# Value products with the probabilities stationary and 64 columns of V moving, in a sparse-attention encoder step

## Chip, cores and metric

The kernel runs on the 8 cores of one Trainium2 chip, as one launch. The metric is the device time of the slowest core in microseconds. Each core takes 128 of the 1024 prompt positions and 4 of the 32 new positions; the cores exchange nothing.

## What is computed

One layer of an encoder step: norm, one input projection, two mixers beside each other (sparse attention with 8 heads of 64, and a gated unit), an output projection with residual, a norm, a SwiGLU FFN with residual, and a last norm. An indexer picks 256 keys for each query. The attention, cut to what the change touches:

```python
logits = jnp.einsum('bthd,btkhd->bthk', q, kg).astype(jnp.float32) * (HEAD_DIM ** -0.5)
logits = jnp.where(valid[:, :, None, :], logits, -jnp.inf)
p = jax.nn.softmax(logits, axis=-1)
attn = jnp.einsum('bthk,btkhd->bthd', p.astype(v.dtype), vg)
h = x + jnp.concatenate([attn, sgu], axis=-1) @ w_out
y = h + (jax.nn.silu(hn @ w_gate) * (hn @ w_up)) @ w_down
```

The kernel gathers nothing: it computes all 1024 logits of a query and adds a mask of very negative numbers.

## The kernel before

All engines run an order written out by hand, and semaphores join them. Every fp32 operand of a large product is split into two fp16 parts, high and low (suffixes `h` and `l`), after a scaling by `WS` = 64 or `XS` = 8. A product is then three fp16 products, high by high, high by low, low by high: `three(out, stationary high, stationary low, moving high, moving low)`. ScalarE makes the high part (a copy to fp16), VectorE or GpSimd the low part (value minus high). A line of the helper `three` (L610 to L612) therefore stands for most products.

The weights come in pieces of 128x1024, through 13 raw buffers that SyncE's queue fills and 7 split buffers `wh`, `wl`: `w_high` (ScalarE, L984) and `w_low` (VectorE, L1254). A raw buffer is loaded again when `w_low` has read it, a split buffer is written again when TensorE has used it.

The stage of the heads comes after the input projection, the search for the keys and the decode part. For each head h:

- `qk(h)`, TensorE: the 128x1024 scores into two PSUM banks; stationary are the queries, 6 products of 512 columns.
- `peak(h + 1)`, VectorE (L1402): adds the mask, takes the maximum, writes the result to `LP[h % 3]`, a ring of three buffers in the region `rn`. Index 0 is the decode part, so the index of a head is one higher.
- `exp(h + 1)`, ScalarE (L1176): exponential in place, with the sum of a row in `rsum`.
- `invert(h + 1)`, VectorE (L1408): the reciprocal of the sum, `rinv`.
- GpSimd (L597): multiplies the row by `rinv` and by 64 and signals `p_ready`.
- `turn(2 + 2 * h)` and `turn(3 + 2 * h)`, TensorE (L848): each transposes four blocks of 128x128 into bank 4 or 5. Such a set of four is a group; groups 0 and 1 belong to the decode part.
- `group_high(g)`, ScalarE (L1193), and `group_low(g)`, VectorE (L1428): the two fp16 parts `PTh`, `PTl` of a group, four buffers each.
- `pv(h)`, TensorE: 24 products into bank 6 (heads 0 to 3) or 7 (heads 4 to 7). Stationary are the 128 columns of V that belong to a pair of heads, moving are the 128 queries, so the result has the features of the pair on its 128 partitions, of which 64 are the head's own.
- `head_outputs(half)`, ScalarE (L1200) and VectorE (L1435): the split of four heads' outputs into `mixh`, `mixl`, in the layout in which the output projection moves them: features on partitions.

In the loop, each engine has the steps of several heads interleaved. TensorE's round h is `turn(2 + 2 * h)`, `qk(h + 2)`, `turn(3 + 2 * h)`, `pv(h - 1)`; ScalarE's is the two high halves and `exp(h + 3)`; VectorE's is a low half, `peak(h + 3)`, the other low half, `invert(h + 3)`.

Behind the loop the output projection runs over eight pieces (`out_piece`, 24 products of 132 columns each, and `last_out_pieces` for the last two together). The pieces of the gated unit come first. The norm follows (L931 is its first product), then the FFN with 66 pieces of weights.

## Time and profile before

| | us |
|---|---|
| median of 3 runs | 406.24 (405.08 to 426.63) |
| profiled execution | 393.1 |
| its span, core 7 | 391.3 |
| spans of the cores | 387.7 to 391.3 |
| TensorE busy, of the span | 339.9 (87%) |
| VectorE busy | 287.6 (73%) |
| ScalarE busy | 247.9 (63%) |
| GpSimd busy | 122.3 (31%) |

The profiled execution is one run, read on its slowest core; a row of the trace has the start of an instruction from the start of the span. Matmuls are pipelined: the duration of one is its latency, and what a stream of them costs is the distance between their starts. Several instructions of one form may be merged into a row with their count (x8). "Idle before" is what the engine waited ahead of the row, and for whom. The granted clock is 1.00 for 2.4 GHz and 0.50 for 1.2 GHz; a value between the two is a mean over a stretch.

### The profile page before, as it was taken

What the parts mean: (1) busy time and instruction counts of PE and PEld (TensorE: products, weight loads), DVE (VectorE), ACT (ScalarE), POOL (GpSimd) and SP (SyncE); (2) the same over time, 40 slices, a digit from 0 to 9 for tenths busy, and PEclk for the clock granted to TensorE, in tenths of its full rate; (3) what the DMA queues carried; (4) which work ended last, traced back from release to release, by engine and by line L of the source; (5) the groups of instructions that cost most, each with busy time, mean ns of one, the idle gap of its engine ahead of it and who ended that gap; (6) DMA issues with size and microseconds to landing.
All of it is one profiled execution on the core that took longest, in us unless ns stands there. A gap on an engine that the chain in (4) does not pass through costs nothing.

```text
span 391.3 us, 8353 instructions; the slowest of 8 cores (387.7 to 391.3 us)
## 1 busy us (share of the span) xinstructions
PE 339.9 (87%) x3321; PEld 233.0 (60%) x3321; DVE 287.6 (73%) x466; ACT 247.9 (63%) x421; POOL 122.3 (31%) x127
## 2 busy tenths in 40 slices
PE   0668994999999999996969699989679999999993
PEld 0226851335444444455434417779669999999993
DVE  1698943657989468889898776766458999979752
ACT  3896223625787468886397676556458888878640
POOL 0003854001767752222436531220243232330000
PEclk9968997899999999997999989999759999999996
DMA  7998699100323021103553417804449999999901
GB/s 170 304 294 256 205 296 292 71 0 2 111 66 108 13 63 54 43 13 97 207 161 109 170 54 248 291 3 145 179 162 255 318 333 338 336 307 325 327 4 55
DMA packets 22591, 66.36 MB, mean 170 GB/s; under 512 B 4264, under 2 KB 6248, under 8 KB 22296
## 3 DMA queue, kind: packets, MB, share of 16 engines
q1 hardware_dynamic: 20904, 64.54, 51.6%
q10 hardware_dynamic: 1456, 0.70, 0.6%
q0 software_dynamic: 192, 0.59, 0.6%
q8 instruction: 26, 0.43, 0.4%
q14 instruction: 13, 0.11, 0.1%
HBM read 64.52 MB, written 1.30 MB: 168 GB/s over the span
## 4 chain that ended last, share of the span: by engine, by line
PE 36%; DVE 21%; issue 18%; ACT 13%; POOL 7%; DMA 3%; SPq 0%; ACTq 0%; POOLq 0%; DVEq 0%
PE PS L610 10%; PE PS L611 10%; PE PS L612 10%; DVE sb_wl L1254 5%; DVE rd L1313 4%; ACT sb_wh L984 3%; DMA rx<-xT 3%; PE PS L825 2%; ACT rd L1076 2%; POOL ring L520 2%; DVE rn L1402 2%; POOL rn L601 1%; DVE rd L1375 1%; DVE rk L416 1%; POOL rk L526 1%
## 5 line engine op out<-in xcount | busy, mean ns | idle before, releaser
L610 PE MATMUL PS<-rn,sb_wh 128*128 128x132 f16 (+2 forms) x744 | 148.8, 243 | 26.4 <-DVE sb_wl L1254 18.6
L611 PE MATMUL PS<-rn,sb_wh 128*128 128x132 f16 (+2 forms) x744 | 148.9, 242 | 0.0
L612 PE MATMUL PS<-rn,sb_wl 128*128 128x132 f16 (+2 forms) x744 | 148.4, 241 | 0.0
L610 PEld LDWEIGHTS PS<-rn,sb_wh 128*128 128x128 f16 x744 | 73.6, 100 | 40.8 <-issue 23.3
L1254 DVE SCALAR_TENSOR_TENSOR sb_wl<-sb_raw,sb_wh 128x1024 f16<-128x1024 f32 x58 | 71.3, 1254 | 17.2 <-ACT sb_wh L984 17.1
L611 PEld LDWEIGHTS PS<-rn,sb_wh 128*128 128x128 f16 x744 | 73.9, 100 | 12.4 <-issue 4.9
L612 PEld LDWEIGHTS PS<-rn,sb_wl 128*128 128x128 f16 x744 | 73.8, 100 | 10.7 <-issue 2.2
L984 ACT ACTIVATE sb_wh<-sb_raw 128x1024 f16<-128x1024 f32 x58 | 59.0, 1046 | 15.0 <-DMA sb_raw<-w 10.5
L1254 DVE SCALAR_TENSOR_TENSOR sb_wl<-rx,sb_wh 128x1024 f16<-128x1024 f32 x41 | 49.1, 1231 | 0.9 <-ACT sb_wh L984 0.8
L1076 ACT ACTIVATE rd<-rs,sb_small 4x1056 f16<-4x1056 f32 x31 | 36.2, 1168 | 18.1 <-DVE sb_small L1321 18.1
L1313 DVE TENSOR_SCALAR_CACHE_REDUCE rd<-rs,sb_small 128x1024 f16<-128x1024 f32 (+1 forms) x33 | 42.1, 1276 | 6.4 <-ACT rs L1125 5.9
L984 ACT ACTIVATE sb_wh<-rx 128x1024 f16<-128x1024 f32 x41 | 41.5, 1048 | 4.0 <-DMA rx<-w 2.3
L610 PE MATMUL PS<-sb_wh,rn 128*128 128x512 f16 (+1 forms) x88 | 33.9, 385 | 0.2 <-DVE sb_wl L1254 0.2
L611 PE MATMUL PS<-sb_wl,rn 128*128 128x512 f16 (+1 forms) x88 | 33.8, 384 | 0.0
L612 PE MATMUL PS<-sb_wh,rn 128*128 128x512 f16 (+1 forms) x88 | 33.6, 382 | 0.0
L604 POOL TENSOR_TENSOR rn<-ru,rn 128x132 f16<-128x132 f32 x22 | 19.1, 869 | 44.4 <-ACT rn L1232 44.4
L520 POOL TENSOR_TENSOR ring<-ring 128x512 f32<-128x512 f32 (+1 forms) x14 | 20.4, 1456 | 38.4 <-DVE ring L1279 37.7
L510 POOL TENSOR_TENSOR ring<-ring,rr 128x512 f32<-128x512 f32 (+3 forms) x16 | 18.0, 1127 | 12.9 <-DVE sb_Ql L1295 3.9
L546 POOL TENSOR_TENSOR rv<-ring,rv 128x512 f16<-128x512 f32 x8 | 9.2, 1156 | 29.6 <-ACT rv L1024 29.6
L499 POOL TENSOR_TENSOR sb_small<-sb_small 128x2 f32<-128x2 f32 x2 | 1.4, 710 | 52.2 <-DVE sb_small L1599 52.2
L1260 DVE SCALAR_TENSOR_TENSOR rn<-rx,sb_small,rn 128x512 f16<-128x512 f32 (+1 forms) x24 | 12.5, 583 | 6.7 <-ACT rn L1000 6.6
L654 PE MATMUL PS<-ring,sb_perm 128*128 128x512 f32 (+3 forms) x32 | 14.3, 531 | 2.6 <-ACT ring L1018 2.6
(224 smaller groups left out, 585.2 us busy)
## 6 DMA issues: line engine op xcount, KB each, us to landing
sb_raw<-w SPq DMA_DIRECT2D x58, 512.0 KB, 7.1
rx<-w SPq DMA_DIRECT2D x41, 512.0 KB, 9.9
rx<-xT SPq DMA_DIRECT2D x4, 512.0 KB, 8.8
rx<-xT SPq DMA_DIRECT2D x2, 1024.0 KB, 14.4
rx<-cache_kT SPq DMA_DIRECT2D x1, 2048.0 KB, 12.4
rx<-cache_v SPq DMA_DIRECT2D x1, 2048.0 KB, 19.4
rr<-rope SPq DMA_DIRECT2D x2, 530.0 KB, 9.0
rd<-xT SPq DMA_DIRECT2D x1, 528.0 KB, 6.5
```

The source lines that it names most:

```text
L510: pool.tensor_tensor(tiles(ra[r % 2], n), tiles(k32[r % 2], n), table(cos, n), ALU.mult).then_inc(cos_done, 1)
L520: pool.tensor_tensor(res, tiles(ra[r % 2], n), tiles(rb[r % 2], n), ALU.add).then_inc(rope_done, 1)
L604: pool.tensor_tensor(actl[:, f], mix32[:, f % GROUPS], acth[:, f], ALU.subtract).then_inc(act_lo, 1)
L610: pe.matmul(out, wht, xht, start=first, stop=False, **kw)
L611: pe.matmul(out, wht, xlt, start=False, stop=False, **kw)
L612: return pe.matmul(out, wlt, xht, start=False, stop=last, **kw)
L654: pe.matmul(bank(4 + r % 2)[:, 0:w], perm[:, :], k32[r % 2][:, 0:w], start=True, stop=True).then_inc(swapped, 1)
L984: act.activation(wh[:, p % NH, :], raw_of(p), ACT.Copy, scale=WS).then_inc(w_hi, 1)
L1076: act.activation(dump2[0:OWN_D, :], scd[0:OWN_D, :], ACT.Sign, scale=-1.0, bias=kth[0:OWN_D, 1:2], accum_out=cnt[0:OWN_D, 1:2]).then_inc(a ...
L1254: dve.scalar_tensor_tensor(out=wl[:, p % NH, :], in0=raw_of(p), scalar=WS, in1=wh[:, p % NH, :], op0=ALU.mult, op1=ALU.subtract).then_inc( ...
L1260: dve.scalar_tensor_tensor(out=xl[:, k, c0:c0 + w], in0=x32[:, k, c0:c0 + w], scalar=gx[:, k:k + 1], in1=xh[:, k, c0:c0 + w], op0=ALU.mult ...
L1313: return dve.tensor_scalar(dump[0:R, 0:S], s[0:R], kth[0:R, j:j + 1], (LESS_START, MOST_LESS - (SD - SURE))[j], ALU.is_lt, ALU.add, accum_ ...
```

## The change

- `pv(h)`: the parts `PTh`, `PTl` are stationary (128 keys by 128 queries) and 64 columns of `Vh`, `Vl` move, so the result has queries on partitions and the head's 64 features as columns. Heads 0 to 3 take the first 256 columns of bank 6, heads 4 to 7 those of bank 7.
- GpSimd's scaling and its semaphore go; `turn` waits for the exponential itself. The factor 64 moves into `group_high` (scale of the copy) and `group_low` (multiply and subtract).
- `invert` goes from the loop (the decode part keeps its own). `scale_outputs(half)` takes its place on VectorE: one reciprocal for four heads and one product of 128x256 from PSUM into `o32`.
- `turn_outputs(half)`: TensorE transposes two blocks of 128x128 of `o32` back into the other half of the bank.
- `head_outputs(half)` reads them with one instruction per engine in place of two.
- The order behind and in the loop moves: `pv(7)` stands behind `out_piece(0)` where it stood behind `out_piece(3)`; the places of the split of the outputs are in the rows below.

```diff
--- before.py
+++ after.py
@@ -221,7 +221,7 @@
         kih, kil = ri(0, [T], F16), ri(T * 2, [T], F16)
         mixh, mixl = ri(0, [KT, OWN], F16), ri(KT * OWN * 2, [KT, OWN], F16)
         vd32 = sb("vd32", [512])
-        od32 = ring(0, [512])
+        od32, o32 = ring(0, [512]), rb[0]
         ru = region("ru", 2 * GROUPS * OWN * 4)
         wi_raw, wi_h, wi_l = ru(0, [KT, 40]), ru(1280, [KT, 40], F16), ru(1920, [KT, 40], F16)
         u32, mix32 = ru(0, [GROUPS, OWN]), ru(GROUPS * OWN * 4, [GROUPS, OWN])
@@ -303,9 +303,10 @@
         spatial_done, gate_sum, gated, gate_hi, gate_lo = (
             sem(s) for s in ("spatial_done", "gate_sum", "gated", "gate_hi", "gate_lo"))
         ws_masked = sem("ws_masked")
-        qk_done, peaked, exp_done, inverted, p_ready, d_p_ready = (
-            sem(s) for s in ("qk_done", "peaked", "exp_done", "inverted", "p_ready", "d_p_ready"))
+        qk_done, peaked, exp_done, inverted, d_p_ready = (
+            sem(s) for s in ("qk_done", "peaked", "exp_done", "inverted", "d_p_ready"))
         turned, pt_hi, pt_lo, pv_done = sem("turned"), sem("pt_hi"), sem("pt_lo"), sem("pv_done")
+        rows_inverted, o_scaled, o_turned = sem("rows_inverted"), sem("o_scaled"), sem("o_turned")
         mix_hi, mix_lo = sem("mix_hi"), sem("mix_lo")
         lp_tail = sem("lp_tail")
         out_column, down_column = sem("out_column"), sem("down_column")
@@ -409,6 +410,10 @@
         def region_of(j):
 
             return bank(j // 3)[:, (j % 3) * OWN:(j % 3 + 1) * OWN]
+
+        def turned_outputs(half):
+
+            return bank(O_BANK + half)[:, 2 * P:4 * P].rearrange("p (i q) -> p i q", i=2)
 
         def x_add(eng, c, to, of, n):
 
@@ -591,10 +596,6 @@
             pool.memset(LPd[0:ROWS_D, SD:9 * P], 0.0).then_inc(lp_tail, 1)
             pool.wait_ge(gate_hi, 1)
             pool.tensor_tensor(mixl[:, GROUPS:KT, :], mix32, mixh[:, GROUPS:KT, :], ALU.subtract).then_inc(gate_lo, 1)
-            for h in range(HEADS):
-
-                pool.wait_ge(inverted, h + 2)
-                pool.tensor_scalar(LP[h % 3], LP[h % 3], rinv[:, h + 1:h + 2], WS, ALU.mult, ALU.mult).then_inc(p_ready, 1)
             own_rstd(h_eps, h_rstd)
             for j in range(KT):
                 pool.wait_ge(hn_hi, j + 1)
@@ -837,7 +838,7 @@
             def turn(g):
                 h, x = divmod(g - 2, 2)
                 if x == 0:
-                    pe.wait_ge(p_ready, h + 1)
+                    pe.wait_ge(exp_done, h + 2)
 
                 pe.wait_ge(pt_hi, g - 1)
                 if g == 3:
@@ -853,16 +854,22 @@
                 if h == 0:
                     pe.wait_ge(gate_sum, 2)
                     pe.wait_ge(v_lo, 8)
-                o = bank(O_BANK + h // 4)[:, (h % 4) * P:(h % 4 + 1) * P]
+                o = bank(O_BANK + h // 4)[:, (h % 4) * HD:(h % 4 + 1) * HD]
                 for x in range(2):
                     g = 2 + 2 * h + x
                     pe.wait_ge(pt_lo, g - 1)
                     for b in range(4):
-                        s, cs = 4 * x + b, slice((h // 2) * P, (h // 2 + 1) * P)
-                        bs = slice(b * P, (b + 1) * P)
-                        last = three(o, Vh[:, s, cs], Vl[:, s, cs], PTh[g % 4][:, bs], PTl[g % 4][:, bs],
+                        s, cs, bs = 4 * x + b, slice(h * HD, (h + 1) * HD), slice(b * P, (b + 1) * P)
+                        last = three(o, PTh[g % 4][:, bs], PTl[g % 4][:, bs], Vh[:, s, cs], Vl[:, s, cs],
                                      s == 0, s == 7)
                 last.then_inc(pv_done, 1)
+
+            def turn_outputs(half):
+                pe.wait_ge(o_scaled, half + 1)
+                for i in range(2):
+                    last = pe.transpose(bank(O_BANK + half)[:, (2 + i) * P:(3 + i) * P],
+                                        o32[:, (2 * half + i) * P:(2 * half + i + 1) * P], ident[:, :])
+                last.then_inc(o_turned, 1)
 
             def out_piece(i):
 
@@ -872,7 +879,7 @@
                     pe.wait_ge(gate_lo, 1)
                     pe.wait_ge(peaked, HEADS + 1)
                 if k == 0:
-                    pe.wait_ge(mix_lo, 1 + 2)
+                    pe.wait_ge(mix_lo, 1 + 1)
                 for j in range(KT):
                     js = slice(j * P, (j + 1) * P)
                     last = three(region_of(j), wh[:, p % NH, js], wl[:, p % NH, js], mixh[:, k, :], mixl[:, k, :],
@@ -882,7 +889,7 @@
             def last_out_pieces():
 
                 pe.wait_ge(w_lo, P_OUT + KT)
-                pe.wait_ge(mix_lo, 1 + 4)
+                pe.wait_ge(mix_lo, 1 + 2)
                 for j in range(KT):
                     js = slice(j * P, (j + 1) * P)
                     for p in (P_OUT + KT - 2, P_OUT + KT - 1):
@@ -916,11 +923,15 @@
                 if h + 2 < HEADS:
                     qk(h + 2)
                 turn(3 + 2 * h)
+                if h == 6:
+                    turn_outputs(0)
                 if h:
                     pv(h - 1)
-            for i in range(4):
+            out_piece(0)
+            pv(HEADS - 1)
+            for i in range(1, 4):
                 out_piece(i)
-            pv(HEADS - 1)
+            turn_outputs(1)
             for i in range(4, KT - 2):
                 out_piece(i)
             last_out_pieces()
@@ -1190,14 +1201,11 @@
                     return
                 if g >= 6:
                     act.wait_ge(pv_done, (g - 2) // 2 - 1)
-                act.activation(PTh[g % 4], bank(4 + g % 2), ACT.Copy).then_inc(pt_hi, 1)
+                act.activation(PTh[g % 4], bank(4 + g % 2), ACT.Copy, scale=WS).then_inc(pt_hi, 1)
 
             def head_outputs(half):
-                o = bank(O_BANK + half).rearrange("p (i e q) -> p i e q", i=2, e=2)
-                act.wait_ge(pv_done, 4 * half + 4)
-                for e in range(2):
-                    rows = slice(HD * e, HD * (e + 1))
-                    act.activation(mixh[rows, 2 * half:2 * half + 2, 0:P], o[rows, :, e, :], ACT.Copy).then_inc(mix_hi, 1)
+                act.wait_ge(o_turned, half + 1)
+                act.activation(mixh[:, 2 * half:2 * half + 2, 0:P], turned_outputs(half), ACT.Copy).then_inc(mix_hi, 1)
 
             exp(0)
             exp(1)
@@ -1215,11 +1223,12 @@
                 group_high(3 + 2 * h)
                 if h + 2 < HEADS:
                     exp(h + 3)
-                if h == 5:
+                if h == 6:
                     head_outputs(0)
-            for p in range(P_FF - 1, P_FF + 3):
+            for p in range(P_FF - 1, P_FF + 2):
                 w_high(p)
             head_outputs(1)
+            w_high(P_FF + 2)
             w_high(P_FF + 3)
             for j in range(KT):
                 act.wait_ge(h_ready, j + 1)
@@ -1425,15 +1434,23 @@
                     return
                 if g >= 6:
                     dve.wait_ge(pv_done, (g - 2) // 2 - 1)
-                dve.tensor_tensor(PTl[g % 4], bank(4 + g % 2), PTh[g % 4], ALU.subtract).then_inc(pt_lo, 1)
+                dve.scalar_tensor_tensor(out=PTl[g % 4], in0=bank(4 + g % 2), scalar=WS, in1=PTh[g % 4], op0=ALU.mult,
+                                         op1=ALU.subtract).then_inc(pt_lo, 1)
+
+            def scale_outputs(half):
+                hs = slice(4 * half + 1, 4 * half + 5)
+                dve.wait_ge(exp_done, 4 * half + 5)
+                dve.reciprocal(rinv[:, hs], rsum[:, hs]).then_inc(rows_inverted, 1)
+                dve.wait_ge(rows_inverted, half + 1)
+                dve.wait_ge(pv_done, 4 * half + 4)
+                dve.tensor_tensor(o32[:, 256 * half:256 * (half + 1)].rearrange("p (h d) -> p h d", h=4),
+                                  bank(O_BANK + half)[:, 0:256].rearrange("p (h d) -> p h d", h=4),
+                                  rinv[:, hs].unsqueeze(2).broadcast_to([P, 4, HD]), ALU.mult).then_inc(o_scaled, 1)
 
             def head_outputs(half):
-                o = bank(O_BANK + half).rearrange("p (i e q) -> p i e q", i=2, e=2)
-                for e in range(2):
-                    rows = slice(HD * e, HD * (e + 1))
-                    dve.wait_ge(mix_hi, 2 * half + e + 1)
-                    dve.tensor_tensor(mixl[rows, 2 * half:2 * half + 2, 0:P], o[rows, :, e, :],
-                                      mixh[rows, 2 * half:2 * half + 2, 0:P], ALU.subtract).then_inc(mix_lo, 1)
+                dve.wait_ge(mix_hi, half + 1)
+                dve.tensor_tensor(mixl[:, 2 * half:2 * half + 2, 0:P], turned_outputs(half),
+                                  mixh[:, 2 * half:2 * half + 2, 0:P], ALU.subtract).then_inc(mix_lo, 1)
 
 
             dve.wait_ge(g_loaded, 16)
@@ -1574,9 +1591,7 @@
             dve.wait_ge(evac, NU)
             dve.scalar_tensor_tensor(out=mix32, in0=mix32, scalar=WS, in1=u32, op0=ALU.mult,
                                      op1=ALU.mult).then_inc(gated, 1)
-            invert(1)
             peak(2)
-            invert(2)
             for p in HEAD_PIECES:
                 w_low(p)
             group_low(1)
@@ -1585,13 +1600,16 @@
                 if h + 2 < HEADS:
                     peak(h + 3)
                 group_low(3 + 2 * h)
-                if h + 2 < HEADS:
-                    invert(h + 3)
                 if h == 5:
+                    scale_outputs(0)
+                if h == 7:
                     head_outputs(0)
-            for p in range(P_FF - 1, P_FF + 3):
+            w_low(P_FF - 1)
+            scale_outputs(1)
+            w_low(P_FF)
+            head_outputs(1)
+            for p in range(P_FF + 1, P_FF + 3):
                 w_low(p)
-            head_outputs(1)
 
             def norm_scale(ms, eps_added, ready, diag_ready, spread):
                 dve.wait_ge(ms, 1)
```

VectorE from the last peak on, before. L1402 is the peak, L1428 a low half, L1408 the reciprocal, L1435 the split of outputs.

```order
L1428 TENSOR_TENSOR rn<-PS,rn 128x512 [waits pv_done,pt_hi]
L1408 RECIPROCAL sb_small<-sb_small 128x1 [waits exp_done]
L1428 TENSOR_TENSOR rn<-PS,rn 128x512 [waits pv_done,pt_hi]
L1402 ISA rn,sb_small<-PS,rs 128x1024 [waits turned,qk_done]
L1402 ISA sb_small 128x1
L1428 TENSOR_TENSOR rn<-PS,rn 128x512 [waits pv_done,pt_hi]
L1408 RECIPROCAL sb_small<-sb_small 128x1 [waits exp_done]
L1435 TENSOR_TENSOR ri<-PS,ri 64x2x128 [waits mix_hi] x2
L1428 TENSOR_TENSOR rn<-PS,rn 128x512 [waits pv_done,pt_hi] x4
```

VectorE at the same place now: L1411 is the peak, L1437 a low half, L1443 and L1446 `scale_outputs(0)`, L1452 the split.

```order
L1437 SCALAR_TENSOR_TENSOR rn<-PS,rn 128x512 [waits pv_done,pt_hi] x2
L1411 ISA rn,sb_small<-PS,rs 128x1024 [waits turned,qk_done]
L1411 ISA sb_small 128x1
L1437 SCALAR_TENSOR_TENSOR rn<-PS,rn 128x512 [waits pv_done,pt_hi]
L1443 RECIPROCAL sb_small<-sb_small 128x4 [waits exp_done]
L1446 TENSOR_TENSOR ring<-PS,sb_small 128x256 [waits pv_done,rows_inverted]
L1437 SCALAR_TENSOR_TENSOR rn<-PS,rn 128x512 [waits pv_done,pt_hi] x4
L1452 TENSOR_TENSOR ri<-PS,ri 128x2x128 [waits mix_hi]
```

The split of the first half has moved from between the peak and group 14 to behind group 17, and the scaling of the outputs stands where the reciprocal and the split were.

ScalarE from the last exponential (L1176) to the fifth weight piece, before. L1193 is a high half, L1200 the split, L984 `w_high`.

```order
L1176 ACTIVATE rn,sb_small<-rn,sb_small 128x1024 [waits peaked]
L1200 ACTIVATE ri<-PS 64x2x128 [waits pv_done]
L1200 ACTIVATE ri<-PS 64x2x128
L1193 ACTIVATE rn<-PS 128x512 [waits pv_done,turned] x4
L984 ACTIVATE sb_wh<-sb_raw 128x1024 [waits out_mm,raw2_loaded]
L984 ACTIVATE sb_wh<-rx 128x1024 [waits out_mm,raw5_loaded]
L984 ACTIVATE sb_wh<-rx 128x1024 [waits out_mm,raw6_loaded]
L984 ACTIVATE sb_wh<-rx 128x1024 [waits out_mm,raw7_loaded]
L1200 ACTIVATE ri<-PS 64x2x128 [waits pv_done]
L1200 ACTIVATE ri<-PS 64x2x128
```

The same place now: L1187 is the exponential, L1204 a high half, L1208 the split, L995 `w_high`.

```order
L1187 ACTIVATE rn,sb_small<-rn,sb_small 128x1024 [waits peaked]
L1204 ACTIVATE rn<-PS 128x512 [waits pv_done,turned] x2
L1208 ACTIVATE ri<-PS 128x2x128 [waits o_turned]
L1204 ACTIVATE rn<-PS 128x512 [waits pv_done,turned] x2
L995 ACTIVATE sb_wh<-sb_raw 128x1024 [waits out_mm,raw2_loaded]
L995 ACTIVATE sb_wh<-rx 128x1024 [waits out_mm,raw5_loaded]
L995 ACTIVATE sb_wh<-rx 128x1024 [waits out_mm,raw6_loaded]
L1208 ACTIVATE ri<-PS 128x2x128 [waits o_turned]
L995 ACTIVATE sb_wh<-rx 128x1024 [waits out_mm,raw7_loaded]
```

The first split stands between groups 15 and 16, the second one weight piece earlier, and each waits for TensorE's transposes in place of the products.

TensorE in round 6, before: L848 is a transpose, the last row the first product of head 5.

```order
L848 MATMUL PS<-sb_ident,rn 128x128 [waits pt_lo,pt_hi,p_ready]
L848 MATMUL PS<-sb_ident,rn 128x128 x3
L848 MATMUL PS<-sb_ident,rn 128x128 [waits pt_lo,pt_hi]
L848 MATMUL PS<-sb_ident,rn 128x128 x3
L610 MATMUL PS<-rn,rv 128x128 [waits pt_lo]
```

The same place now: L849 is `turn`, L870 `turn_outputs(0)`.

```order
L849 MATMUL PS<-sb_ident,rn 128x128 [waits pt_lo,pt_hi,exp_done]
L849 MATMUL PS<-sb_ident,rn 128x128 x3
L849 MATMUL PS<-sb_ident,rn 128x128 [waits pt_lo,pt_hi]
L849 MATMUL PS<-sb_ident,rn 128x128 x3
L870 MATMUL PS<-sb_ident,ring 128x128 [waits o_scaled]
L870 MATMUL PS<-sb_ident,ring 128x128
L611 MATMUL PS<-rv,rn 128x64 [waits pt_lo]
```

The transposes of the outputs of heads 0 to 3 stand ahead of the products of head 5, and wait for VectorE.

## Rows read from the trace of the kernel before

**Rows 1.** Cores: span and mean granted TensorE clock.

```profile
core 6: 387.7 us, clock 0.955
core 7: 391.3 us, clock 0.940
```

**Rows 2.** Stretch, length; busy us: PE, PEld, DVE, ACT, POOL; clock, DMA share, GB/s.

```profile
236.00:258.00 22.00, 21.00 (x210) 16.16 (x209) 15.70 (x32) 13.54 (x25) 5.60 (x5) 1.00 0.72 240
288.00:300.00 12.00, 12.00 (x170) 12.00 (x169) 7.51 (x9) 7.91 (x14) 1.79 (x3) 0.80 0.73 212
```

**Rows 3.** Chain of waits, one head: start us, us, what.

```profile
240.97 1.22 DVE rn L1402
...
244.59 1.21 DVE rn L1402
```

**Rows 4.** Timeline of that head, ScalarE, VectorE, GpSimd: start us, us, instruction.

```profile
242.22 1.15 ACT L1176 ACTIVATE rn<-rn,sb_small 128x1024 f32<-128x1024 f32 x1 [1.41 <-DVE sb_small L1402]
...
243.37 1.06 ACT L1193 ACTIVATE rn<-PS 128x512 f16<-128x512 f32 x2
...
243.50 0.16 DVE L1408 RECIPROCAL sb_small<-sb_small 128x1 f32<-128x1 f32 x1 [0.71 <-ACT rn L1176]
243.98 0.69 DVE L1428 TENSOR_TENSOR rn<-PS,rn 128x512 f16<-128x512 f32 x1 [0.32 <-ACT rn L1193]
...
243.75 1.12 POOL L597 TENSOR_SCALAR rn<-rn,sb_small 128x1024 f32<-128x1024 f32 x1 [2.50 <-DVE sb_small L1408]
```

**Rows 5.** TensorE in that head, timeline: score products, then value products.

```profile
241.80 0.38 PE L610 MATMUL PS<-rk,sb_Qh 128*128 128x512 f16 x1
...
243.09 0.27 PE L848 MATMUL PS<-sb_ident,rn 128*128 128x128 f32 x1
...
243.53 0.22 PE L610 MATMUL PS<-rn,rv 128*128 128x128 f16 x1
...
244.81 0.22 PE L612 MATMUL PS<-rn,rv 128*128 128x128 f16 x1
```

**Rows 6.** Products with 8 moving columns: first, last, and their weight loads.

```profile
48.44 0.17 PE L610 MATMUL PS<-ru,rn 128*128 128x8 f16 x1
...
49.02 0.17 PE L612 MATMUL PS<-ru,rn 128*128 128x8 f16 x1
...
L610 PEld LDWEIGHTS PS<-ru,rn 128*128 128x128 f16 x8 | 0.6, 96 | 0.0
```

**Rows 7.** End of the heads and output projection: ScalarE, VectorE, TensorE.

```profile
257.86 0.77 ACT L1200 ACTIVATE ri<-PS 64x256 f16<-64x256 f32 x2
...
260.78 1.20 ACT L1193 ACTIVATE rn<-PS 128x512 f16<-128x512 f32 x2 [1.04 <-PE PS L848]
264.16 1.06 ACT L984 ACTIVATE sb_wh<-sb_raw 128x1024 f16<-128x1024 f32 x1 [2.18 <-PE PS L612]
...
258.25 0.87 DVE L1435 TENSOR_TENSOR ri<-PS,ri 64x256 f16<-64x256 f32 x2
259.28 1.29 DVE L1428 TENSOR_TENSOR rn<-PS,rn 128x512 f16<-128x512 f32 x2 [0.15 <-ACT rn L1193]
...
260.11 1.23 PE L848 MATMUL PS<-sb_ident,rn 128*128 128x128 f32 x8 [0.72 <-DVE rn L1428]
261.18 0.22 PE L610 MATMUL PS<-rn,rv 128*128 128x128 f16 x1
...
262.51 0.22 PE L610 MATMUL PS<-ri,sb_wh 128*128 128x132 f16 x1
...
274.92 0.33 PE L931 MATMUL PS<-sb_per_feature,rn 128*128 128x1 f32 x2
```

**Rows 8.** End of the FFN: last split of a weight, first product after it.

```profile
374.26 1.23 DVE L1254 SCALAR_TENSOR_TENSOR sb_wl<-rx,sb_wh 128x1024 f16<-128x1024 f32 x1
...
380.50 0.33 PE L931 MATMUL PS<-sb_per_feature,rn 128*128 128x1 f32 x2
```

**Rows 9.** A stretch ahead of the heads, columns as in rows 2.

```profile
210.00:220.00 10.00, 7.30 (x70) 4.29 (x69) 7.90 (x8) 5.74 (x10) 9.69 (x7) 1.00 0.47 160
```

## The prediction

> **What bounds the kernel now.** I read the spans of the cores first: core 7 is the slowest, 391.3 us, and the time of that execution is 393.1 us, so 1.8 us lie around the span. Core 6 takes 387.7 us at a mean clock of 0.955 where core 7 has 0.940 [rows 1]. That is the noise floor of a small change: how long TensorE sits at half clock moves a core's span by up to 3.6 us.
>
> Then the stages. The heads run from about 235 to 262 us, the output projection to 275 us, the norm to 288 us and the FFN to 380 us. In the stretch of the heads TensorE is busy 21.0 of 22.0 us at full clock [rows 2], which looks like a bound. The chain of waits says otherwise: it goes from one peak on VectorE at 240.97 to the next at 244.59, 3.62 us per head [rows 3], and between the two it touches no product. Rows 4 show the members: the peak of one head (1.22 us) releases ScalarE's exponential at 242.22, whose end lets the high half of the next turned group start at 243.37; the low half follows at 243.98, and the next peak starts 0.61 later. 1.25 + 1.15 + 0.61 + 0.61 = 3.62. GpSimd's scaling (243.75, 1.12 us) hangs beside this ring: it ends at 244.87, while the high half of that head is not taken before the next round of the ring. The reader should see a ring of two engines, with TensorE full but not asked for anything earlier.
>
> TensorE's own work per head: score products from 241.80 to 243.09, 1.29 us; value products 24, from 243.53 to 244.81 for 23 steps, so 55.7 ns each and 1.33 us together [rows 5]; eight transposes at 1.07 us / 8 = 0.134 us each [rows 7]. Sum 3.69 us if nothing overlaps, against a period of 3.62: it just fits.
>
> **The change part by part.** *Value products.* Their count stays at 24 a head, the moving operand goes from 128 to 64 columns. Between 512 columns (1.29 / 6 = 215 ns) and 128 (55.7 ns) a column costs 0.415 ns [rows 5], so 64 columns come to 29 ns. There could be a floor from loading 128 stationary columns for each product. The nearest rows are products with the same 128x128 fp16 stationary tile, fresh for each, and 8 moving columns: 48.44 to 49.02 for 23 steps, 25.2 ns [rows 6]. So the cost is between 25.2 ns and no gain at 55.7 ns; I take 29 ns, since the rows of 8 columns show that the floor lies below it. Per head 0.70 us in place of 1.33, so 0.64 us less.
> The weight loads of those same products last 96 ns each [rows 6], yet the products start a quarter of that apart. The Trainium skill (TensorE: Matmul & The Clock Gate, LDWEIGHTS) says that a load takes its column count divided by 1.2 in ns, an estimate of 107 ns for 128 columns, and that would make this change useless or harmful. The rows of 8 columns speak against reading it as a spacing; by the page the sum would be a loss (rival c).
>
> *Inside the ring* this gain is worth nothing: the ring has no product in it. The reciprocal (0.16 us) leaves VectorE, but it stands in a gap, with 0.71 us idle ahead of it and 0.32 behind [rows 4]. The eight scalings of GpSimd (1.12 us each) leave too, off the ring. What is late next is the same ring. The factor 64 moves into ScalarE's copy (same operation with a scale) and VectorE's low half (a subtraction becomes multiply and subtract, one pass over the same 512 elements). The weights' low half is that operation at 1.23 us for 1024 elements, 0.61 per 512 [rows 8], the subtraction costs 0.69 [rows 4]. It reads PSUM where the row reads SBUF, so I take no difference; between -0.08 and +0.08 a head over eight heads it is -0.6 to +0.6 us, kept for the range.
>
> *First half of the outputs.* ScalarE's two copies at 257.86 (0.77 us) stand on the ring just ahead of group 14 [rows 7]. They move behind groups 14 and 15 and become one copy. Group 14 then starts at 257.86 and everything behind it comes 0.79 us earlier: VectorE's group 14 from 259.28 to 258.49, TensorE's transposes from 260.11 to 259.32, the products of head 6 from 261.18 to 260.39. What is new here must fit into gaps. On VectorE one reciprocal of four columns (0.16) and a product of 128x256 from PSUM (the subtractions at 258.25 are 0.87 for two with 256 elements each, so 0.43 [rows 7]) come to about 0.7 us with their wait, in the gap of 0.71 + 0.16 + 0.32 = 1.19 us between two groups [rows 4]. Its wait for the products of head 3 is met one head earlier. Behind it on VectorE are the low halves of groups 14 to 17. TensorE's two transposes of the output (0.27 us) fall into the idle 0.72 us ahead of 260.11. ScalarE's copy, between 0.38 and 0.77 us, falls into the 1.04 us in which it waits ahead of groups 16 and 17. If one of these covers were missing, it would cost 0.3 to 0.7 us.
>
> *End of the stage.* From 261.18 on TensorE runs without a break to 274.92: head 6, eight output pieces, head 7. Head 6 takes 1.33 us, so a piece is (274.92 - 262.51 - 1.33) / 8 = 1.385 us [rows 7]. Both heads shrink by 0.64 us: -1.28. Two transposes of the second half stand in this stretch: +0.27 us. Does a wait open? Head 7 now follows piece 0, at 260.39 + 0.70 + 1.385 = 262.47. Its last low half is ready at about 260.78 + 1.20 - 0.79 + 0.69 = 261.9. The scaled outputs come behind the first weights' low half: ScalarE starts that piece 0.27 us after piece 0 ends (264.16 against 263.90 in the rows), so 262.7, + 1.05 + 1.23 = 265.0, + 0.7 = 265.7. The second transposes come after piece 3, at 263.17 + 3 x 1.385 = 267.3, so they do not wait. Copy and subtraction follow until 268.8. The last two pieces need them, and start at 267.6 + 2.77 = 270.4. Slack 1.6 us. Behind these waits on ScalarE and VectorE only FFN weights are queued, and those are not used before 287 us. SP issues the loads that wait for these two splits up to 1 us later, in a stretch where the queue is not full.
>
> Sum: -0.79 - 1.28 + 0.27 = **-1.8 us** at the end of the output projection (273.1 in place of 274.9).
>
> *Behind it.* Norm and FFN are unchanged. The FFN runs on TensorE without a wait for weights, but the margin is thin: the last low half ends at 374.26 + 1.23 = 375.5, and its pair of pieces is used from 380.50 - 2.77 = 377.7 [rows 8], 2.2 us. That margin exceeds 1.8, and the freeing of the buffers moves with TensorE, so the gain passes through. The clock decides the rest: in 288 to 300 it averages 0.80, that is 4.8 us at half clock, into the FFN [rows 2]. If it comes back at the same moment, the 1.8 us gained are run at half speed and 0.9 is left; if it comes back earlier, more than 1.8 is.
>
> **The rivals.** (a) *The products do not get shorter*: spacing stays at 55.7 ns. Then -0.79 + 0.27 = -0.5 us, 405.7 us. Rows 6 speak against it. (b) *The ring itself speeds up*, if the wait for GpSimd was holding it through TensorE, whose last product at 244.81 and next transposes meet the scaling's end at 244.87. Its upper bound is TensorE's relief of 0.64 us over the six heads of the loop, 3.8 us more: 400.6 us. The gap of 1.41 us in which ScalarE waits for the peak, not for a transpose [rows 4], speaks against it. (c) *Slower: weight loads set the spacing.* At the 100 ns that a load of 128 columns lasts, a head's value products take 2.4 us, TensorE needs 1.29 + 1.07 + 2.4 = 4.76 us a head against 3.62, which is +1.14 over each of six heads and +1.07 for each of the last two, 9.0 us; less the 0.5 of (a) it is +8.5, 414.7 us. It decides from a spacing of (3.62 - 2.36) / 24 = 52 ns upwards. Rows 6 speak against it. It is the rule on LDWEIGHTS in the Trainium skill's page TensorE: Matmul & The Clock Gate, by whose estimate of 107 ns the time would be 416 us. (d) *The clock falls in the heads*, because TensorE's share drops from all to 3.06 of 3.62 us. At half clock it would need 6.1 us a head, 2.5 over the ring, +15 less 1.8: 419 us. It decides from 1.81 us of work per head at full clock. In 210 to 220 us, TensorE is busy 7.3 of 10 us and the clock is 1.00 [rows 9], lower than the 0.85 that is left here.
>
> **How the numbers follow.** The median of the runs shown is 406.24 us, 13.1 above the profiled execution, with another run at 405.08; the trace has no place for those 13 us, and I carry them along unchanged. 393.1 - 1.8 = 391.3 for the profiled execution; 406.24 - 1.8 = 404.4 us for the median. The forecast has a chance of 0.65, (a) 0.12, (b) 0.08, (c) 0.03, (d) 0.03; 0.09 is for what I have not seen, and for disturbed runs. The range: below, (b) at 400.6; above, a gain that is lost, with the +0.6 us of the low halves, 1.2 us between two runs and up to 1 us of clock, 409. So 400.5 to 409. What a measurement can tell from no change is about 2%, 8 us: the forecast, (a) and (b) lie within it, (c) and (d) beyond it on the slow side, and the unseen 0.09 I split 0.04 faster, 0.03 within, 0.02 slower. Within 0.88, faster 0.04, slower 0.08.
>
> **What would show it.** Value products 29 ns apart; peaks still 3.62 us apart on VectorE; GpSimd idle there; TensorE idle about half a us a head at full clock; group 14 on ScalarE straight behind the last exponential; the transition to the norm 1.8 us earlier against the first peak; no wait ahead of the last two pieces. Wrong would be: peaks closer or farther apart, a product spacing over 52 ns, half clock before 262 us, or a wait for the low half of the outputs.

## The result and the profile after

The changed kernel is faster by a third of a per cent: ratio 0.9967, 95% interval 0.9954 to 0.998, so about 1.3 us, between 0.8 and 1.8. Its median over 21 runs is 391.69 us (390.94 to 411.19). The median of the kernel before over 21 runs is 394.44 us (392.06 to 426.63), not the 406.24 of the three runs shown. Runs of over 404 us, of either kernel, are those in which cores of a die show a lower clock, and no ratio or mean here counts them; by their times ten of the 21 before are such runs, with the first three among them, and the other eleven have a median of 392.56 us. The profiled execution fell from 393.1 to 391.51 us.

Cores 6 and 7, against [rows 1]:

```profile
core 6: 388.7 us, clock 0.939
core 7: 389.6 us, clock 0.934
```

The stretches of [rows 2] on core 7 (busy us of TensorE, its weight loads, VectorE, ScalarE, GpSimd; clock; DMA):

```profile
236.00:258.00 22.00, 18.12 (x212) 12.95 (x210) 15.19 (x27) 13.58 (x25) 0.00 (x0) 1.00 0.78 239
288.00:300.00 12.00, 12.00 (x192) 12.00 (x191) 9.67 (x12) 8.35 (x16) 2.29 (x4) 0.91 0.72 234
```

In the stretch of the heads TensorE is busy 18.1 of 22 us, where it was 21.0, and the clock stays at 1.00. GpSimd has nothing there.

The chain of waits, against [rows 3], still goes from peak to peak:

```profile
240.78 1.21 DVE rn L1411
...
244.40 1.22 DVE rn L1411
```

244.40 - 240.78 = 3.62 us, to the hundredth what it was. The timeline of that head shows the same members as [rows 4], without reciprocal and scaling:

```profile
242.03 1.15 ACT L1187 ACTIVATE rn<-rn,sb_small 128x1024 f32<-128x1024 f32 x1 [1.41 <-DVE sb_small L1411]
...
243.18 1.06 ACT L1204 ACTIVATE rn<-PS 128x512 f16<-128x512 f32 x2
...
240.78 1.21 DVE L1411 CUSTOM_DVE_ANT_0 rn<-PS,rs 128x1024 f32<-128x1024 f32 x1
...
243.79 0.69 DVE L1437 SCALAR_TENSOR_TENSOR rn<-PS,rn 128x512 f16<-128x512 f32 x1 [1.19 <-ACT rn L1204]
```

The exponential starts 1.25 us after the peak, the high half 1.15 later, the low half 0.61 later, the next peak 0.61 later. The low half with its multiplication (L1437) takes 0.69 us as the subtraction did.

TensorE in that head, against [rows 5]: the first and the last of 24 value products, and the next transposes.

```profile
243.21 0.19 PE L611 MATMUL PS<-rv,rn 128*128 128x64 f16 x1
...
243.88 0.19 PE L613 MATMUL PS<-rv,rn 128*128 128x64 f16 x1
244.62 0.63 PE L849 MATMUL PS<-sb_ident,rn 128*128 128x128 f32 x4 [0.55 <-DVE rn L1437]
```

23 steps in 0.67 us are 29.1 ns each. TensorE then waits 0.55 us for the low half of the ring.

The end of the heads and the output projection, against [rows 7]: ScalarE, then VectorE, then TensorE.

```profile
257.67 1.06 ACT L1204 ACTIVATE rn<-PS 128x512 f16<-128x512 f32 x2
258.62 0.38 ACT L1208 ACTIVATE ri<-PS 128x256 f16<-128x256 f32 x1
259.78 1.20 ACT L1204 ACTIVATE rn<-PS 128x512 f16<-128x512 f32 x2 [0.77 <-PE PS L849]
262.52 1.06 ACT L995 ACTIVATE sb_wh<-sb_raw 128x1024 f16<-128x1024 f32 x1 [1.54 <-PE PS L613]
...
267.52 0.39 ACT L1208 ACTIVATE ri<-PS 128x256 f16<-128x256 f32 x1 [0.48 <-PE PS L870]
...
257.00 0.17 DVE L1443 RECIPROCAL sb_small<-sb_small 128x4 f32<-128x4 f32 x1
257.21 0.42 DVE L1446 TENSOR_TENSOR ring<-PS,sb_small 128x256 f32<-128x256 f32 x1
258.28 1.29 DVE L1437 SCALAR_TENSOR_TENSOR rn<-PS,rn 128x512 f16<-128x512 f32 x2 [0.64 <-ACT rn L1204]
...
264.95 0.42 DVE L1446 TENSOR_TENSOR ring<-PS,sb_small 128x256 f32<-128x256 f32 x1
...
267.94 0.42 DVE L1452 TENSOR_TENSOR ri<-PS,ri 128x256 f16<-128x256 f32 x1 [1.03 <-ACT ri L1208]
...
257.70 0.43 PE L870 MATMUL PS<-sb_ident,ring 128*128 128x128 f32 x2
...
259.11 1.23 PE L849 MATMUL PS<-sb_ident,rn 128*128 128x128 f32 x8 [0.29 <-DVE rn L1437]
260.18 0.19 PE L611 MATMUL PS<-rv,rn 128*128 128x64 f16 x1
...
260.88 0.22 PE L611 MATMUL PS<-ri,sb_wh 128*128 128x132 f16 x1
...
267.10 0.39 PE L870 MATMUL PS<-sb_ident,ring 128*128 128x128 f32 x2
267.32 0.22 PE L611 MATMUL PS<-ri,sb_wh 128*128 128x132 f16 x1
...
272.86 0.33 PE L942 MATMUL PS<-sb_per_feature,rn 128*128 128x1 f32 x2
```

ScalarE takes group 14 straight behind the exponential (257.67) and the split of the first outputs behind group 15 (258.62, 0.38 us). On VectorE the scaling (257.00 and 257.21) is over at 257.63, ahead of group 14. On TensorE the products of head 6 take from 260.18 to 260.88, 0.70 us. The two transposes of the second half hold the output pieces for 0.22 us (267.10 to 267.32, where the next piece starts), and the split they feed ends at 268.36, 1.7 us before the last two pieces start (272.86 - 2.77 = 270.09).

The length of the stage is taken from the first peak of the loop, here before and after on core 7:

```profile
237.33 1.22 DVE L1402 CUSTOM_DVE_ANT_0 rn<-PS,rs 128x1024 f32<-128x1024 f32 x1
...
237.14 1.22 DVE L1411 CUSTOM_DVE_ANT_0 rn<-PS,rs 128x1024 f32<-128x1024 f32 x1
```

From the first peak of the loop to the first product of the norm it was 274.92 - 237.33 = 37.59 us on core 7, and is 272.86 - 237.14 = 35.72. All eight cores show the same to 0.03 us: 37.58 before, 35.72 after. **The stage is 1.86 us shorter.**

The end of the FFN, against [rows 8]:

```profile
372.03 1.22 DVE L1263 SCALAR_TENSOR_TENSOR sb_wl<-rx,sb_wh 128x1024 f16<-128x1024 f32 x1
...
379.21 0.38 PE L942 MATMUL PS<-sb_per_feature,rn 128*128 128x1 f32 x2
```

The last split ends at 373.25, and its pair of pieces starts 2.77 us ahead of 379.21, at 376.4: 3.2 us of margin, it was 2.2.

From the first product of the norm to the end of the span, however, the median core takes 116.3 us, where it took 115.4. So of 1.86 us this pair of profiles shows about 1 at the end. Core 5 from 272 to 296 us, before:

```profile
272.00:296.00 24.00, 18.44 (x232) 16.59 (x229) 14.91 (x30) 14.19 (x30) 8.68 (x11) 0.79 0.48 152
```

and after:

```profile
272.00:296.00 24.00, 18.46 (x215) 16.61 (x213) 13.99 (x28) 13.70 (x30) 8.19 (x11) 0.72 0.51 177
```

The granted clock is the third number from the right. 0.79 over 24 us means 10.1 us at half clock, 0.72 means 13.4. Before, five cores have 0.79 and three 0.72, after, all eight have 0.72. Whether that belongs to the change or to the pair of executions, one profile of each cannot say. The timed runs say more of the whole: the mean core span is 387.94 us with the change and 389.90 and 389.76 us in two sessions of the kernel before, so 1.8 to 2.0 us less, at a mean granted clock of 0.945 against 0.946 and 0.947.

### The profile page after: what moved, and what is told of

It is laid out like the page before. It is cut to its first block, busy times and chain, and to the rows that moved or that the text cites. A ratio compares the mean times of both kernels' runs of the same rounds, so it can differ in the third digit from the quotient of the medians.

```text
span 389.6 us, 8347 instructions; the slowest of 8 cores (386.6 to 389.6 us)
## 1 busy us (share of the span) xinstructions
PE 336.7 (86%) x3325; PEld 229.5 (59%) x3325; DVE 285.8 (73%) x460; ACT 246.9 (63%) x419; POOL 114.4 (29%) x119
## 4 chain that ended last, share of the span: by engine, by line
PE 34%; DVE 19%; issue 18%; ACT 15%; POOL 9%; DMA 3%; SPq 0%; ACTq 0%; POOLq 0%; DVEq 0%
PE PS L611 9%; PE PS L612 8%; PE PS L613 8%; DVE sb_wl L1263 4%; POOL ring L525 4%; DVE rd L1322 4%; ACT sb_wh L995 3%; DMA rx<-xT 3%; PE PS L797 3%; ACT rd L1087 2%; DVE rn L1411 2%; PE PS L826 2%; DVE rn L1269 2%; POOL rn L602 1%; DVE rk L421 1%
## 5 line engine op out<-in xcount | busy, mean ns | idle before, releaser
L995 ACT ACTIVATE sb_wh<-sb_raw 128x1024 f16<-128x1024 f32 x58 | 58.9, 1046 | 13.7 <-DMA sb_raw<-w 9.8
L1087 ACT ACTIVATE rd<-rs,sb_small 4x1056 f16<-4x1056 f32 x31 | 36.2, 1168 | 18.1 <-DVE sb_small L1330 18.1
L995 ACT ACTIVATE sb_wh<-rx 128x1024 f16<-128x1024 f32 x41 | 41.5, 1048 | 3.8 <-DMA rx<-w 2.4
L515 POOL TENSOR_TENSOR ring<-ring,rr 128x512 f32<-128x512 f32 (+3 forms) x16 | 18.1, 1134 | 12.8 <-DVE sb_Ql L1304 3.9
L1437 DVE SCALAR_TENSOR_TENSOR rn<-PS,rn 128x512 f16<-128x512 f32 x16 | 10.8, 688 | 7.9 <-ACT rn L1204 7.9
```

What stands on the lines that cost most here:

```text
L515: pool.tensor_tensor(tiles(ra[r % 2], n), tiles(k32[r % 2], n), table(cos, n), ALU.mult).then_inc(cos_done, 1)
L995: act.activation(wh[:, p % NH, :], raw_of(p), ACT.Copy, scale=WS).then_inc(w_hi, 1)
L1087: act.activation(dump2[0:OWN_D, :], scd[0:OWN_D, :], ACT.Sign, scale=-1.0, bias=kth[0:OWN_D, 1:2], accum_out=cnt[0:OWN_D, 1:2]).then_inc(a ...
```

## The experiments

"Stage" is the time from the first peak of the loop to the first product of the norm, the median of eight cores, which vary by 0.05 us at most. The mean core span is taken over the cores of all timed runs that count; its standard error is 0.1 to 0.3 us, and up to 0.5 for the reordered ring, which has few runs. The two kernels that take the reordered ring apart have one profile each that counts, and no ratio.

| kernel | stage us | ratio to the kernel before | mean core span, beside that of the kernel before |
|---|---|---|---|
| before | 37.58 | 1 | 389.90, 389.76 (two sessions) |
| after | 35.72 | 0.9967 [0.9954, 0.998] | 387.94 (another session) |
| split moved alone | 36.76 | 0.997 [0.9949, 0.999] | 389.18, 389.90 |
| after, GpSimd's pass kept | 35.71 | 0.9963 [0.9934, 0.9992] | 388.34, 389.90 |
| after, 128 columns moving | 36.92 | 0.9986 [0.9956, 1.0015] | 389.44, 389.90 |
| after, ring reordered | 31.65 | 0.9861 [0.9827, 0.9896] | 384.95, 389.90 |
| before, ring reordered | 38.87 | 1.0068 [1.0044, 1.0091] | 391.90, 389.76 |
| after, filled gap | 35.71 | 0.9929 [0.9906, 0.9952] | 386.58, 389.76 |
| before, filled gap | 37.58 | 0.9969 [0.9945, 0.9992] | 388.66, 389.76 |
| after, reordered and filled | 31.64 | 0.9827 [0.9792, 0.9862] | 382.01, 389.76 |

### One part alone: the place of the split

In the kernel before, first on ScalarE, then on VectorE:

```diff
-                if h == 5:
+                if h == 6:
                     head_outputs(0)
...
-                if h == 5:
+                if h == 7:
                     head_outputs(0)
```

> The kernel before, with one edit: the split of the first four heads' outputs stands behind groups 14 and 15 on ScalarE and behind group 17 on VectorE. My theory: the 0.79 us of the changed kernel's gain that I put down to this place come alone, so from the first peak to the first product of the norm 36.8 us in place of 37.58, and about 0.5 to 0.8 us less in all, if the clock behind it does not take it back. Rival (the value products are what opens the stage): nothing, 37.6 us.

Stage 36.76 us, 0.82 shorter, and the mean core span 0.7 us shorter, both as forecast. ScalarE's timeline shows the two groups directly behind the exponential, and the two old copies behind them, in time it waited through before:

```profile
258.07 1.06 ACT L1193 ACTIVATE rn<-PS 128x512 f16<-128x512 f32 x2
259.02 0.77 ACT L1200 ACTIVATE ri<-PS 64x256 f16<-64x256 f32 x2
```

The copies had cost 0.79 us only by standing on the ring. This part needs nothing of the rest of the change.

### GpSimd's pass kept

```diff
+            for h in range(HEADS):
+                pool.wait_ge(exp_done, h + 2)
+                pool.tensor_scalar(LP[h % 3], LP[h % 3], 1.0, 1.0, ALU.mult, ALU.mult).then_inc(p_ready, 1)
...
-                    pe.wait_ge(exp_done, h + 2)
+                    pe.wait_ge(p_ready, h + 1)
```

> The changed kernel, with GpSimd's pass over the probabilities kept (a multiplication by 1, and the transposes wait for it). Theory: the pass hangs beside the ring, peaks stay 3.62 us apart and the stage stays at 35.7 us. Rival: GpSimd's removal is part of the gain; then the stage is longer by some tenths of a us per head.

Stage 35.71 us, unchanged, with eight passes of 1.04 us back in it (duration min/median/max, first and last start):

```profile
L601 POOL TENSOR_SCALAR rn<-rn x8: 1034/1043/1045, 226.1 to 257.2; 128x1024 f32<-128x1024 f32 x8
```

In this order of work, GpSimd's 8 us were worth nothing in the stage.

### 128 columns moving again

```diff
-                        last = three(o, PTh[g % 4][:, bs], PTl[g % 4][:, bs], Vh[:, s, cs], Vl[:, s, cs],
+                        last = three(o[:, 0:n], PTh[g % 4][:, bs], PTl[g % 4][:, bs], vh, vl,
```

`vh` and `vl` are the head's 64 columns and the 64 behind them, `n` is 128 (64 for the last block of head 7, which is three products). `o` is widened to 128 columns.

> The changed kernel, with 128 columns of V moving in each value product in place of 64; the second 64 results are overwritten or unused. Theory: the spacing returns to 55 to 56 ns, the ring stays at 3.62 us a head, and only heads 6 and 7 count, each 0.64 us longer: stage 37.0 us in place of 35.7. Rival: the six heads of the loop count too, then it is over 38 us.

Stage 36.92 us, 1.20 longer, which is the two heads behind the ring and not eight; the peaks stay 3.62 us apart. The spacing is again that of the kernel before. First and last product of head 6, core 5:

```profile
257.95 0.22 PE L612 MATMUL PS<-rv,rn 128*128 128x128 f16 x1
...
259.23 0.22 PE L614 MATMUL PS<-rv,rn 128*128 128x128 f16 x1
```

23 steps in 1.28 us are 55.7 ns each.

### The ring reordered

```diff
+            group_high(2)
             for h in range(HEADS):
-                group_high(2 + 2 * h)
                 group_high(3 + 2 * h)
+                if h == 6:
+                    head_outputs(0)
+                if h + 1 < HEADS:
+                    group_high(4 + 2 * h)
                 if h + 2 < HEADS:
                     exp(h + 3)
-                if h == 6:
-                    head_outputs(0)
```

> The changed kernel, with ScalarE taking the first group of the next head ahead of the exponential and no longer behind it (an order only; no work changes). Theory: the ring of peak, exponential, high half, low half is cut, and the period falls from 3.62 us to what TensorE needs for a head, 3.0 to 3.1 us; with six periods the stage is 3 us shorter, 32.7 us, and the kernel 2.5 to 3.5 us faster than the changed one. Rival (the period is held by something else, TensorE's queue or the buffers): period unchanged.

Stage 31.65 us, 4.07 shorter than in the changed kernel; ratio 0.9861, so 5.5 us (4.1 to 6.8) off the kernel before. The forecast of 32.7 was too high by a us. The mean core span is 3.0 us below that of the changed kernel, with an error of 0.5 and in another session; why it is not the whole 4.07 stays open. ScalarE, VectorE and TensorE of core 5, and its busy times from 238 to 252 us:

```profile
244.19 0.60 ACT L1204 ACTIVATE rn<-PS 128x512 f16<-128x512 f32 x1 [0.57 <-PE PS L849]
244.69 1.14 ACT L1187 ACTIVATE rn<-rn,sb_small 128x1024 f32<-128x1024 f32 x1
...
242.59 1.23 DVE L1413 CUSTOM_DVE_ANT_0 rn<-PS,rs 128x1024 f32<-128x1024 f32 x1
...
245.49 1.23 DVE L1413 CUSTOM_DVE_ANT_0 rn<-PS,rs 128x1024 f32<-128x1024 f32 x1
...
243.52 0.64 PE L849 MATMUL PS<-sb_ident,rn 128*128 128x128 f32 x4
...
246.42 0.31 PE L849 MATMUL PS<-sb_ident,rn 128*128 128x128 f32 x1
...
238.00:252.00 14.00, 14.00 (x182) 10.44 (x181) 12.54 (x21) 11.69 (x21) 0.00 (x0) 1.00 0.98 341
```

ScalarE's high half now stands ahead of the exponential. From the third period on, peaks are 2.90 us apart (the first two periods are 2.35 and 2.77), and so are TensorE's transposes, with no wait ahead of them, and TensorE is busy in all of the 14 us: it is the bound. My 3.06 us for a head had the transposes at 0.134 us each, taken from a row with a wait in it; here eight cost about 0.90 us.

### The same order in the kernel before

The same edit on ScalarE, in the kernel before (with its own place of the split).

> The kernel before, with the same reordering of ScalarE as in the experiment on the order of the ring (first group of the next head ahead of the exponential), all else as before. Theory: TensorE needs 3.69 us a head here with 128 columns moving, and transposes wait for GpSimd, so the period stays at 3.6 to 3.7 us: the reordering is worth 4 us only together with the 64 columns. Rival: the shorter products have nothing to do with it, and the period falls to 2.8 us here as well.

Stage 38.87 us, 1.3 longer, and 0.7% slower: worse than either theory. ScalarE, VectorE, GpSimd and TensorE of core 5:

```profile
242.94 1.14 ACT L1176 ACTIVATE rn<-rn,sb_small 128x1024 f32<-128x1024 f32 x1
...
246.33 0.60 ACT L1193 ACTIVATE rn<-PS 128x512 f16<-128x512 f32 x1 [1.55 <-PE PS L848]
246.82 1.14 ACT L1176 ACTIVATE rn<-rn,sb_small 128x1024 f32<-128x1024 f32 x1
...
244.20 0.16 DVE L1410 RECIPROCAL sb_small<-sb_small 128x1 f32<-128x1 f32 x1 [1.38 <-ACT rn L1176]
...
244.46 1.12 POOL L597 TENSOR_SCALAR rn<-rn,sb_small 128x1024 f32<-128x1024 f32 x1 [2.76 <-DVE sb_small L1410]
...
245.63 0.66 PE L848 MATMUL PS<-sb_ident,rn 128*128 128x128 f32 x4 [0.15 <-POOL rn L597]
```

A ring that I had not counted closes here: exponential at 242.94, reciprocal at 244.20, GpSimd from 244.46, transposes at 245.63 behind GpSimd, high half at 246.33, and only then the next exponential at 246.82, 3.88 us after the last. The wait for GpSimd, harmless before, becomes the longest path.

Two more kernels separate GpSimd from the width. In both the ring is reordered in the changed kernel.

> The reordered ring with 128 columns of V moving (the second 64 results unused), GpSimd out of it. It separates the two reasons for which the reordering did not pay in the kernel before. Theory: TensorE sets the period and 24 products at 55.7 ns cost 0.64 us more than at 29, so 2.90 + 0.64 = 3.54 us a head in the steady part. Rival: GpSimd's pass alone had been the reason, then the period stays at 2.9.

> The reordered ring with 64 columns moving and GpSimd's pass kept (a multiplication by 1). Theory: exponential, GpSimd, transposes and high half become a ring of their own, 1.15 + 0.2 + 1.05 + 0.1 + 0.6 + 0.5 = 3.6 us, above TensorE's 2.9; so 3.6 us a head. Rival: TensorE alone sets the period, 2.9.

With 128 columns (VectorE's peaks, core 0) they are 3.51 us apart, stage 35.91:

```profile
245.20 1.22 DVE L1416 CUSTOM_DVE_ANT_0 rn<-PS,rs 128x1024 f32<-128x1024 f32 x1
...
248.71 1.22 DVE L1416 CUSTOM_DVE_ANT_0 rn<-PS,rs 128x1024 f32<-128x1024 f32 x1
```

With GpSimd's pass (TensorE's transposes, core 5) the distance is 3.61 us, behind a wait for GpSimd, stage 35.44:

```profile
245.27 0.66 PE L852 MATMUL PS<-sb_ident,rn 128*128 128x128 f32 x4 [0.52 <-POOL rn L601]
...
248.88 0.66 PE L852 MATMUL PS<-sb_ident,rn 128*128 128x128 f32 x4 [0.52 <-POOL rn L601]
```

Against the reordered kernel's 31.65 us, 128 columns cost 4.26 us, of which 1.2 are heads 6 and 7, and GpSimd's pass costs 3.79. So the order is worth 4.07 us with both parts of the change, the 64 columns and no pass ahead of the transposes, 1.0 us with 128 columns (36.92 to 35.91) and 0.3 us with the pass (35.71 to 35.44).

### The gap ahead of the FFN filled

```diff
+            def warm(n):
+                for _ in range(n):
+                    pe.matmul(bank(7)[:, 384:512], Kh[:, 0, 0:P], Kh[:, 0, 0:P], start=True, stop=True,
+                              skip_group_check=True)
...
                 last.then_inc(done, 1)
+                warm(n)
                 pe.wait_ge(diag_ready, 1)
...
-            own_rms(h_sq, h_ms, h_diag, h_spread)
+            own_rms(h_sq, h_ms, h_diag, h_spread, 12)
+            warm(12)
...
                             pe.wait_ge(hn_lo, k + 1)
+                            if k:
+                                warm(4)
```

`Kh` holds keys that nobody needs any more; `n` is 12 in the norm ahead of the FFN and 0 in the last one.

> The changed kernel, with 52 products whose results nobody reads, put into TensorE's idle time between the output projection and the FFN. Theory: the granted clock stays at 1.00 there, or half clock is shorter than the 10 to 14 us of the profiles, and the FFN's start is not run at half speed: 1.5 to 2.5 us less. Rival: the products cost time, the clock falls all the same, and it gets up to 1 us longer.

> The kernel before with the same 52 products. Its distance to the changed kernel with them tells whether the change's gain passes through the norm and the FFN when the clock does not differ: theory, core spans 1.86 us apart, as the stage itself is. Rival: some of the gain is lost in the FFN to its loads; then they are at most 1.3 us apart.

Core 5 of the changed kernel with the fill, 272 to 296 us:

```profile
272.00:296.00 24.00, 22.21 (x306) 21.01 (x305) 16.33 (x26) 15.07 (x29) 9.59 (x12) 0.86 0.60 200
```

The clock averages 0.86, 6.7 us at half clock: it did not stay at 1.00, and the half clock got shorter. From the norm on, the median core takes 114.8 us in place of 116.3 (after) and 114.9 in place of 115.4 (before). By the mean core spans the fill is worth 1.4 us in the changed kernel (387.94 to 386.58, two sessions), just short of the forecast, and 1.1 us in the kernel before (389.76 to 388.66). The two kernels with the fill are **2.08 us apart**, with an error of about 0.23, and their stages 1.87. The gain of the stage is not lost in the FFN. The clock was not equal even so: in this stretch it is 0.86 on all eight cores of the changed kernel, and 0.93 on five and 0.86 on three of the kernel before.

### Both together

> The changed kernel with the reordered ring and with the 52 products. Theory: both effects add up, 5.9 us from the stage of the heads and 1.5 to 2.5 us from the clock, so 385 to 387 us in the runs. Rival: the FFN, whose loads were within 2.2 us of TensorE, takes part of it back; then it is not faster than the reordered kernel alone.

Median 386.22 us (384.55 to 388.47), ratio 0.9827: 6.8 us (5.4 to 8.2) faster than the kernel before, 5.5 us below the median of the changed one, and inside the forecast. Against the filled kernel with the old order the mean core span is 4.6 us shorter (386.58 to 382.01, error 0.3) where the stage gives 4.07, so nothing is taken back. It is the fastest version of this study.

## Why the prediction was right and where it was wrong

**The time.** 404.4 us was forecast in a range of 400.5 to 409, and 391.69 was measured. The step that failed is the one that carried the 13.1 us between profiled execution and median along as if the kernel took them. The trace had no place for them, and the text said so; they belonged to the three runs: the eleven of 21 runs that count have a median of 392.56 us, 0.5 below the profiled execution and not 13.1 above it. The range stood on the same base at both ends, rival (b) with it. The estimate for the profiled execution, 393.1 - 1.8 = 391.3, was 0.2 us off that execution's 391.51; that it is so near is in part luck, since the cores of one execution differ by 3.6 us and the gain of the slowest core was 1.3 and not 1.8. A median of three runs 13 us above a profiled execution with normal clocks should have widened the range down to it.

**What bounded the kernel.** Right: the ring of peak, exponential, high half and low half, 3.62 us. The period did not move, with GpSimd's pass or without, with 64 columns or 128, and it fell to 2.90 us when the order on ScalarE cut the ring. One size beside it was wrong: 3.69 us of work on TensorE cannot fit in a period of 3.62. The price of a transpose, 0.134 us, had a wait in it. Eight take about 0.9 us and not 1.07, which makes TensorE's work 3.5 us a head before, and puts the prices of the rivals (c) and (d) too high.

**Value products.** 29 ns forecast, 29.1 measured. Rival (a), no shorter products, and rival (c), spacing by the weight loads, are out. Each of these products has a load of 128 columns too, of 98 ns. By the rule on LDWEIGHTS in the Trainium skill (TensorE: Matmul & The Clock Gate), 128 columns divided by 1.2 give an estimate of 107 ns for one load. The trace is near to it for the load itself; as a spacing of products, which rival (c) made of it, the trace contradicts it.

**The 0.79 us of the moved split.** Right, and 0.82 when made alone.

**Heads 6 and 7.** -1.28 forecast; the wide version costs 1.20 on the same place, with the last three products of head 7 left at 64 columns.

**The transposes of the outputs.** +0.27 forecast, 0.22 measured. All covers held: the scaling on VectorE, the copy on ScalarE, and 1.7 us of slack ahead of the last two pieces, where 1.6 was forecast.

**The sum.** -1.8 us forecast at the end of the output projection, -1.86 measured.

**Passing through.** The mean core gains 1.8 to 2.0 us in the timed runs, of different sessions, and 2.08 us (error 0.23) with the fill in both kernels, in one session. So the FFN takes nothing back, as forecast. The slowest core, which is the metric, gains 1.3 us (0.8 to 1.8), and why it gains less is not shown. The stretch at half clock is one candidate: in the pair of profiles five of eight cores had a shorter one before the change, in the pair with the fill again five, and the fill shows that it is worth 0.5 to 1.5 us. The mean clocks of the timed runs lean the same way, but little: 0.945 after against 0.946 and 0.947 before, and 0.952 against 0.956 with the fill. Whether the change makes the stretch longer stays open.

**Rival (b)**, a faster ring through GpSimd's removal, did not occur. Its neighbour did, in a form that I had not thought of: the change makes a faster order pay. **Rival (d)**, half clock in the heads: 1.00 at 18.1 of 22 us busy.

## What to carry to other kernels

A busy engine beside a ring of waits is not the bound, and making its work shorter gives only what stands outside the ring: here 1.2 of the 5 us that eight heads save on TensorE. But it changes which order is best. After such a change, ask again what each engine could take earlier. Here one move in ScalarE's order shortened the stage by 4.07 us where the change itself gave 1.86, and the same move in the kernel before cost 0.7%. And a base time from three runs that disagrees with the profiled execution is a warning about the runs, so state a range that holds both.

## What the runs showed of the hardware

- fp16 products with a fresh 128x128 stationary tile start 55.7 ns apart with 128 moving columns, 29.1 with 64, and 25.2 with 8. The loads last 96 to 100 ns and lie beside other products.
- VectorE's multiply and subtract of 128x512 from PSUM takes 0.69 us, as the plain subtraction does.
- 52 products that nobody reads, in the 13 us between two stages, raise the mean clock of the stretch from 0.72 to 0.86. They are worth 1.4 us of mean core span in the changed kernel and 1.1 us in the one before, 0.3 to 0.4%.
